# ScalarE makes all four copies of held gate and up weights of a pass, VectorE none

## The diff under test

All `act.copy` of `cur_g` are now in ScalarE's program. The first two copies for the next pass follow the silu of the pass, the two later copies follow the evacuation of the product before (`keep_y`) and the scatter index, and the copies of the down weights come behind them. For pass 0 ScalarE makes the four copies behind the shared expert. VectorE's program keeps the turning of the gathered block, the gating and the hidden block. A semaphore for the clearing of the second block is merged with another.

```diff
@@ ScalarE @@
+            def gate_up_place(p):
+                e = act.value_load(tab[0:1, bass.ds(p * 2 + 3, 1)], min_val=0, max_val=E - 1)
+                return e, act.snap(((e + 1) % NB) * EW)
+
+            def copy_gate_up(e, w0):
+                act.wait_ge(s_w, e + 2)
+                w = wring[:, bass.ds(w0, 2 * CW)].rearrange("p (u k f) -> p u k f", u=2, k=KD)
+                for k in range(0, HELD_KS, 2):
+                    act.copy(cur_g[:, :, k:k + 2, :], w[:, :, k:k + 2, :]).then_inc(s_cgu, 1)
+
+            def copy_later_gate_up(p, w0):
+                w = wring[:, bass.ds(w0, 2 * CW)].rearrange("p (u k f) -> p u k f", u=2, k=KD)
+                for k in range(0, HELD_KS, 2):
+                    act.wait_ge(s_gur, p * 2 + (k // 2 + 1))
+                    act.copy(cur_g[:, :, k:k + 2, :], w[:, :, HELD_KS + k:HELD_KS + k + 2, :]).then_inc(s_cgu, 1)
...
             def open_pass(p, q):
                 w = down_weights(p)
+                e, held = gate_up_place(p + 1)
                 block_silu(q, p + (NT + 1))
-                return w
+                copy_gate_up(e, held)
+                return w, held
+
+            def copy_weights(p, w, held):
+                copy_later_gate_up(p + 1, held)
+                copy_down(*w)
 
             def close_pass(p, q, w):
                 keep_y(p + (NT + 1), 1 - q, p * 16 + 16 * q)
                 scatter_index(p - 1, 1 - q)
-                copy_down(*w)
-
+                copy_weights(p, *w)
+
+            e, held = gate_up_place(0)
+            act.wait_ge(s_gst, 16)
+            copy_gate_up(e, held)
+            copy_later_gate_up(0, held)
             w = open_pass(0, 0)
             act.sem_inc(s_cdn, FJ)
...
             scatter_index(-1, 1)
-            copy_down(*w)
+            copy_weights(0, *w)
...
+            copy_later_gate_up(passes(-2), held)
             copy_down(*down_weights(more * 2 + (LEAST - 2)))
+            w = down_weights(more * 2 + (LEAST - 1))
+            e, held = gate_up_place(more * 2 + (LEAST - 1))
             block_silu(0, passes(NT - 1))
+            copy_gate_up(e, held)
+            copy_later_gate_up(passes(-1), held)
             act.wait_ge(s_hm, passes(NT - 1))
@@ VectorE @@
             shared_mid(3)
             scatter_tables()
-            dve.wait_ge(s_gst, 16)
-            copy_gate_up(*gate_up_weights(0))
             turn_block(0, 64)
...
             with dve.Fori(0, last, 2) as i:
-                _, w0 = gate_up_weights(i)
                 for q in range(2):
-                    copy_later_gate_up(i + q, w0)
-                    e, w0 = gate_up_weights(i + (q + 1))
                     turn_block(1 - q, i * 32 + 64 * (q + 1))
                     gather_index(i + (q + 3), 1 - q)
                     gated(i + q, q, i + (q + NT + 1), i + (q + NT))
-                    dve.wait_ge(s_gu, i + (q + NT + 1))
-                    copy_gate_up(e, w0)
                     keep_hidden(q, i + (q + NT + 2), i + (q + NT + 1))
```

More of the change, by code:

```diff
@@ L288, in build @@
         s_wrow = [sem(f"ada_half_row_loaded{i}") for i in range(2)]
-        s_pz = sem("ada_sums_cleared")
+        s_pz = sem("ada_sums_and_second_block_cleared")
         s_pmul = sem("ada_half_row_times_silu")
@@ L378, in build @@
         s_routed = sem("all_scattered")
-        s_xgz = sem("second_block_cleared")
         s_yin = [sem(f"rows_of_tile_loaded{i}") for i in range(NT)]
@@ L577, in _ @@
                 pool.tensor_tensor(part[:, 2048:], part[:, 2048:], wrow[1], ALU.add).then_inc(s_part[1], 1)
-            pool.memset(xg1[:], 0.0).then_inc(s_xgz, 1)
+            pool.memset(xg1[:], 0.0).then_inc(s_pz, 1)
             hrows = hbuf.rearrange("t (h n) -> (t h) n", h=4)
@@ L615, in _ @@
             gather(0, 0, 1)
-            pool.wait_ge(s_xgz, 1)
+            pool.wait_ge(s_pz, 2)
             gather(1, 1, 1)
@@ L940, in _ @@
             scatter_index(more * 2 + (LEAST - 5), 1)
-            copy_down(*w)
-            w = open_pass(more * 2 + (LEAST - 3), 1)
+            copy_weights(passes(-4), *w)
+            w, held = open_pass(more * 2 + (LEAST - 3), 1)
             act.wait_ge(s_dn, passes(NT - 2))
@@ L954, in _ @@
             act.wait_ge(s_dn, passes(NT))
-            copy_down(*down_weights(more * 2 + (LEAST - 1)))
+            copy_down(*w)
             keep_y(passes(NT), 0, landed(0))
@@ L1764, in _ @@
             block_table()
[L1766 to L1780, removed]
             def turn_block(q, gathered):
@@ L1866, in _ @@
                 q = k % 2
-                _, w0 = gate_up_weights(more * 2 + (LEAST + k))
-                copy_later_gate_up(passes(k), w0)
                 if k < -1:
-                    e, w0 = gate_up_weights(more * 2 + (LEAST + 1 + k))
                     n_gathered = dve.snap(more * 64 + 32 * (LEAST + 2 + k + q))
@@ L1875, in _ @@
                 gated(more * 2 + (LEAST + k), q, passes(NT + 1 + k), passes(NT + k))
[L1876 to L1882, removed]
+                keep_hidden(q, passes(NT + 2 + k), passes(NT + 1 + k))
                 if k == -2:
```

## The program it belongs to

```python
def swiglu(t, wg, wu, wd):
    return (jax.nn.silu(t @ wg) * (t @ wu)) @ wd

def expert_block(args):
    tok, wb, e = args
    xb = t_pad[tok]                      # 1024 wide
    yb = swiglu(xb, w_e_gate[e], w_e_up[e], w_e_down[e])   # 1024 -> 256 -> 1024
    return yb * wb[:, None]
...
routed = jax.ops.segment_sum(yb.reshape(P, d), slot_tok, num_segments=T + 1)[:T]
shared = swiglu(t, w_sh_gate, w_sh_up, w_sh_down)
return (routed + shared).astype(h.dtype).reshape(b, n, d)
```

## Where the time went without the edit

| what | value |
|---|---|
| median of 3 runs | 973.63 us |
| the profiled execution: its own time, and its span | 974.33 us, 972.2 us |
| TensorE busy | 929.7 us (96%) |
| VectorE, ScalarE, GpSimd busy | 545.9, 325.6, 440.6 us |
| VectorE, first copies between passes (L1774), 104 of them | 69.1 us, 707 ns each |
| VectorE, later copies in a pass (L1780), 104 of them | 72.6 us, 698 ns each |
| ScalarE, copies of held down weights (L842), 104 of them | 103.6 us, 1046 ns each |
| TensorE idle before L1279 (gate and up), waiting for L1774 | 3.4 us in two waits, the longer 2.8 us |
| gate and up of a usual pass in the chain of waits; the one at 674.63 us | 6.87 us; 8.62 us |
| down of a usual pass in the chain of waits | 3.43 us |
| DMA share and rate, 400 to 900 us | 1.02 to 1.03, 379 to 403 GB/s |

### One profiled run, no edit

How to read it: one execution, slowest core, us unless ns; L and a number is a source line. 1 busy time by engine, 2 the same in 40 slices (tenths; PEclk the granted TensorE clock), 3 DMA queues, 4 the chain that set the end, 5 groups by cost and what they waited for, 6 DMA issues and landing times.

```text
span 972.2 us, 15078 instructions
## 1 busy us (share of the span) xinstructions
PE 929.7 (96%) x4315; PEld 406.3 (42%) x4316; DVE 545.9 (56%) x869; ACT 325.6 (33%) x541; POOL 440.6 (45%) x342
## 2 busy tenths in 40 slices
PE   3899999999999999999999999998999999999995
PEld 1644444577555553333333333333333333333332
DVE  1327779788247875545555555553554555555466
ACT  4211221377334432233223222322223322322322
POOL 0311343000001117777677767675667767676501
PEclk9999999999999999999999999999999999999998
DMA  9964543250321979999999999999999999999995
GB/s 366 350 251 176 214 173 108 85 231 2 130 86 62 365 274 378 394 404 397 391 390 399 406 394 401 401 404 400 404 403 383 389 391 383 387 379 379 347 351 130
DMA packets 68594, 300.28 MB, mean 309 GB/s; under 512 B 20779, under 2 KB 22283, under 8 KB 39507
## 3 DMA queue, kind: packets, MB, share of 16 engines
q1 hardware_dynamic: 41668, 261.69, 67.0%
q0 software_dynamic: 25840, 36.05, 13.8%
q10 hardware_dynamic: 1056, 2.18, 0.6%
HBM read 285.37 MB, written 62.92 MB: 358 GB/s over the span
## 4 chain that ended last, share of the span: by engine, by line
PE 71%; DMA 20%; DVE 3%; SPq 2%; issue 1%; ACT 1%; POOL 0%; ACTq 0%; DVEq 0%; POOLq 0%
PE psum L1279 26%; DMA wring<-in_w_e_down 13%; PE psum L1032 13%; PE psum L1294 12%; PE psum L1123 3%; PE psum L1103 3%; DMA heads<-in_w_ada 3%; PE psum L1094 2%; PE psum L1070 2%; DMA wring<-expert_sums 2%; PE psum L1242 2%; PE psum L1305 2%; PE psum L1008 1%; DMA wring<-in_w_e_up 1%; PE psum L1265 1%
## 5 line engine op out<-in xcount | busy, mean ns | idle before, releaser
L1279 PE MATMUL psum<-wring,xres 128*64 x832 | 369.0, 597 | 3.5 <-DVE rows L1774 3.4
L1279 PE MATMUL psum<-rows,xres 128*64 128x512 f32 x832 | 369.0, 597 | 0.0
L588 POOL DMA_INDIRECT xg<-h_rows,gidx x208 | 220.1, 1058 | 160.5 <-issue 76.2
L1279 PEld LDWEIGHTS psum<-wring,xres 128*64 128x64 f32 x832 | 113.0, 138 | 213.8 <-issue 213.6
L1294 PE MATMUL psum<-wring,rows 128*64 x416 | 187.1, 593 | 1.1 <-ACT rows L842 1.1
L1294 PE MATMUL psum<-rows 128*64 128x512 f32 x416 | 187.1, 593 | 0.0
L1780 DVE COPY rows<-wring 128x1024 f32 x104 | 72.6, 698 | 131.6 <-PE psum L1279 131.6
L1279 PEld LDWEIGHTS psum<-rows,xres 128*64 128x64 f32 x832 | 113.2, 138 | 0.0
L1784 DVE STREAM_TRANSPOSE xres<-xg 128x1024 f32<-128x1024 f32 x52 | 106.5, 2048 | 11.8 <-issue 8.5
L842 ACT COPY rows<-wring 128x1024 f32 x104 | 103.6, 1046 | 9.2 <-PE psum L1294 7.2
L1294 PEld LDWEIGHTS psum<-wring,rows 128*64 128x64 f32 x416 | 56.8, 137 | 118.6 <-issue 118.6
(11 more groups left out here) (280 smaller groups left out, 1002.7 us busy)
## 6 DMA issues: line engine op xcount, KB each, us to landing
wring<-in_w_e_gate SPq DMA_DIRECT2D x64, 1024.0 KB, 10.0
wring<-in_w_e_up SPq DMA_DIRECT2D x64, 1024.0 KB, 14.3
wring<-in_w_e_down SPq DMA_DIRECT2D x64, 1024.0 KB, 16.6
ring<-in_w_ada SPq DMA_DIRECT2D x20, 1024.0 KB, 5.0
wring<-expert_sums SPq DMA_DIRECT2D x8, 1024.0 KB, 12.4
ring<-in_w_in SPq DMA_DIRECT2D x3, 2048.0 KB, 25.6
heads<-in_w_ada SPq DMA_DIRECT2D x4, 1024.0 KB, 23.0
ring<-in_w_out SPq DMA_DIRECT2D x1, 4096.0 KB, 12.9
```

The costliest lines, as they stand in the source:

```text
L588: pool.indirect_dma_start(xg[q][:, 256 * s:256 * s + 256], None, hrows, bass.IndirectOffsetOnAxis(gidx[:, q, s:s + 1].bitcast(U32), 0), bo ...
L1279: last = pe.matmul(pp[2][SUB * g:SUB * g + SUB, 512 * q:512 * q + 2 * F] .rearrange("p (u f) -> p u f", u=2), xT[:, q, k, SUB * g:SUB * g ...
```

## Expected

TensorE was taken to bound the kernel from about 380 to 909 us, the weight DMA just as full. Late start 5.65 less stall 4.55 gives +1.1, plus perhaps 1 for small waits: 973.6 + 2.1 = 975.7 us, range 971.5 to 983.

## On the chip

New time over old: 1.005, so close to no change.

The changed kernel takes 978.09 us (median of 10 runs, 976.32 to 981.45), the kernel before 973.58 us beside it (median of 10). The ratio is 1.005, 95% interval 1.0034 to 1.0065: slower by 3.3 to 6.3 us. The profiled execution took 977.3 us, with a span of 975.5 us.

The account below looks back on a forecast made before the run.

Parts of the forecast that it names:

- A steady pass stays as it is: Steady passes: ScalarE's later copy ends near 610.4, wanted by the matmul pair at 610.67, leaving 0.2 to 0.3 us.
- The 1 us allowed for small waits: Over the passes: perhaps 1 us added because the later copy is tight before its matmul pair.
- The first pass starts 3.9 us late: Start of the passes: TensorE starts near 376.5, 3.9 us late, then runs slowly for 1.75 us; together 5.65 us.
- 0.4 + 1.3 = 1.7 us: Before ScalarE's first copy of pass 0: 0.4 us for issuing the store, about 1.3 us for reading the table.
- The weights have a backlog: Weight DMA, share 1.02: weight arrival hardly moves though TensorE comes later, so the stall of 4.55 us vanishes.
- the old stall of 4.55 us: Where TensorE once ran ahead of the weight DMA: 2.80 us waiting plus 1.75 us of slow matmuls, expected to vanish.
- the credit: The 4.55 us stall at late weights, subtracted from the 5.65 us late start, leaving net +1.1 us.
- A change within 0.3%: Whole kernel: time within 0.3% of before, chance 0.48, against 0.42 for slower and 0.1 for faster.

## Looking back

### Why the prediction was right, and where a step of it failed

The main cause: ScalarE makes the first two copies of pass 0 only behind its last shared evacuation, so that TensorE, which had gone from the shared expert into the passes without a gap, waits 4.5 us, and about four of the sixteen matmul pairs of its first pass then run at half speed. Those two copies alone, put on ScalarE in the kernel before, made it 979.8 against 973.2 us; with those two alone given back to VectorE the changed kernel took 974.6 against 973.2 us; with ScalarE making them earlier in its order it took 972.7 against 974.5 us. For the other 206 copies no cost could be measured (ratio 1.0008, at most 1.0021).

- *A steady pass stays as it is, with 0.2 to 0.3 us of margin.* Right. The later copy takes 1.05 us and ends 0.35 us ahead of its matmul pair; the pairs keep their 0.43 us spacing. The 1 us allowed for small waits did not come.
- *The first pass starts 3.9 us late and then runs slowly for another 1.75 us.* Right, a little low. The wait was 4.52 us. Between ScalarE's evacuation and its copy lay 2.1 us for issuing the store and reading the table, where 0.4 + 1.3 = 1.7 us had been allowed (ScalarE reads two values there, VectorE had read one), and another 0.3 us passed from the copy's end to the first matmul. The first gate and up took 8.60 us against the usual 6.87: 1.73 us. Together 6.2 against 5.65 us.
- *The weights have a backlog, so their arrival hardly moves, and the old stall of 4.55 us vanishes.* This is the step that failed. The prediction took a DMA share of 1.02 for a queue that does not notice when TensorE is late. But every load waits until a pass has released its slot, and the queue held less than the time to the next release: the last load issued before the passes, at 371.96 us, had landed after 11.8 us, and the next went out 13.1 us behind it, at 385.06 instead of 379.74 us. The DMA share fell to 0.05 for 2 us; from 375 to 400 us, 4.3 us of full transfer were missing. The copy of the late weights could start 301.1 us after the end of the shared expert before the change (673.74 - 372.68), 301.1 with the first two copies given back to VectorE, but 305.8 us in the changed kernel (677.68 - 371.93) and 305.6 with the two copies alone on ScalarE. It moved by 4.7 us, about what the first matmul had moved. With ScalarE making the two copies earlier, where nothing drained, it was 302.7 us: one trace of a kernel leaves some 1.6 us of doubt here. The wait stayed, 2.12 us where it had been 2.80, and slow matmuls came behind it as before (8.78 against 8.62 us): 0.5 us of the late start was taken up, not 4.55. The size of the credit was wrong as well: with 2 MB of weights left out of the kernel before, so that it had no such wait, it ran only 1.3 us faster (971.87 against 973.17 us, ratio 0.9967 to 0.9993), so the old wait was worth 3.2 us at most, not 4.55. That the drained queue carries the delay is read from these traces; a deeper ring was not tried.

So the sum was 5.65 - 4.55 + 1 = 2.1 us where the traces have 6.2 - 0.5 = 5.7 us up to the end of that wait, 5.2 us from the end of the shared expert to the held down copy near the end of the passes (917.82 - 371.93 = 545.9 against 913.38 - 372.68 = 540.7 us), and the medians 4.5 us. The two profiled executions are only 3.3 us of span apart: in the changed one the shared expert ended 0.75 us earlier, and the last scatter with the idle time before it was 0.9 us shorter. The forecast of 975.7 us had the direction, and its range of 971.5 to 983 held the time, but it had less than half of the size, because a credit was counted that the queue did not give. A change within 0.3% had been called the likeliest outcome (0.48); it came out 0.5% slower, which had been given 0.42. That the wait for weights gives no such credit was tested apart: with 2 MB of weights left out of both kernels neither waits there, and they are 4.2 us apart (976.07 and 971.87 us) against 4.5 us with full loads. The spread of the runs leaves about 2.4 us on this comparison: it rules out a credit of 4.55 us, not one of 0.5 us.

### What to carry to other kernels

When work moves to another engine, look first at its first use: an engine with half of its time free can still be late once, if its program puts the new work behind something that ends late. Idle time can take up a delay only if what ends it does not itself depend on the delayed engine; a DMA queue that is busy all the time but fed by releases of that engine can run dry and then moves with it. So compare the time between issue and landing at that point with the time to the next issue (here 11.8 against 13.1 us); the share, 1.02 before and after, did not show it. And where the profile names the last semaphore of several as the releaser, check that its work belongs to the instruction that waited: here it named a transpose of the next pass.

### What the runs showed of the hardware

A wait's length alone does not tell what TensorE's clock does after it. After 4.5 us the granted clock fell to half (1.2 of 2.4 GHz) each time, at once or after the first pair, and the first gate and up of sixteen pairs took 8.60, 8.80 and 10.12 us against 6.87 in three kernels that start alike. After 2.80 us in the kernel before the matmuls ran at half at once (8.62 us); after 2.59 us with the first copies back on VectorE they did not (7.09 us); after 2.12 us in the changed kernel two pairs ran at full speed and the next four at half (8.78 us). And after 3.38 us, with ScalarE copying earlier, all ran at full speed (7.09 us), so the longer wait cost less than the shorter ones. The Trainium skill's page "TensorE: Matmul & The Clock Gate", Part 1, says that the number of slow matmuls at a kernel's start differs from run to run of the same kernel. Each trace here is of another kernel, but their scatter (8.60 to 10.12 us after like waits) is of that kind, so a price of 1.75 us read from one execution may not hold for the next.

Reading small integers from SBUF into registers shows as "issue": 1.34 us ahead of VectorE's copy with one table entry. On ScalarE it was 2.10 and 2.02 us with two and 1.57 us with one, but these hold about 0.35 us for issuing a store. Within the passes such reads delay no matmul: with them on VectorE or on ScalarE a pass takes 10.74 us.
